# First attention: one set of transposes placed ahead of the next scores, a return load on another queue, one subtraction placed later

**Trace summary.** How to read it: one execution, slowest core, us unless ns; L and a number is a source line. 1 busy time by engine, 2 the same in 40 slices (tenths; PEclk the granted TensorE clock), 3 DMA queues, 4 the chain that set the end, 5 groups by cost and what they waited for, 6 DMA issues and landing times.

```text
span 2673.1 us, 51534 instructions
## 1 busy us (share of the span) xinstructions
PE 2609.2 (98%) x20596; PEld 2393.9 (90%) x20596; DVE 1588.5 (59%) x2587; ACT 1141.9 (43%) x2385; POOL 1026.8 (38%) x846
## 2 busy tenths in 40 slices
PE   8999999999999999999999999999999999999998
PEld 6878777666669999999999999978999999999998
DVE  3234257777554676666667762185277566566775
ACT  4032323666551644444434352086264444443335
POOL 2422010222223387777740021236158777871000
PEclk9999999999999999999999999999999999999999
DMA  7764312310434222323276331100323222238533
GB/s 231 235 178 154 81 48 76 92 33 2 134 101 148 77 90 94 102 90 110 94 251 204 93 91 41 50 7 17 98 65 107 94 94 98 86 103 296 166 93 106
DMA packets 259249, 289.39 MB, mean 108 GB/s; under 512 B 43194, under 2 KB 194927, under 8 KB 257906
## 3 DMA queue, kind: packets, MB, share of 16 engines
q1 hardware_dynamic: 248272, 251.19, 29.9%
q0 software_dynamic: 7616, 30.14, 3.7%
q10 hardware_dynamic: 3122, 4.76, 0.5%
HBM read 219.29 MB, written 73.54 MB: 110 GB/s over the span
## 4 chain that ended last, share of the span: by engine, by line
PE 66%; DVE 4%; POOL 1%; issue 1%; ACT 1%; DMA 1%; SPq 0%; DVEq 0%; POOLq 0%; ACTq 0%
PE ps L2607 32%; PE ps L3180 16%; PE ps L2408 8%; PE ps L2424 3%; PE ps L3518 1%; PE ps L3378 1%; DVE part L2767 1%; PE ps L3499 1%; PE ps L3482 1%; PE ps L2076 1%; PE ps L2064 1%; PE ps L2111 0%; DMA arena<-in_w_gate_up 0%; DVE arena L3607 0%; DVE d_blo L3124 0%
## 5 line engine op out<-in xcount | busy, mean ns | idle before, releaser
L2607 PE MATMUL ps<-part,block_hi 128*128 128x272 f32 x4768 | 791.0, 288 | 7.4 <-POOL block_lo L2895 5.0
L2607 PEld LDWEIGHTS ps<-part,block_hi 128*128 128x128 f32 x4768 | 674.5, 188 | 8.9 <-issue 7.7
L2607 PE MATMUL ps<-part,block_lo 128*128 128x272 f32 x2672 | 530.5, 289 | 0.0
L2895 POOL TENSOR_TENSOR block_lo<-arena,block_hi 128x512 fp32r<-128x512 f32 x296 | 448.7, 1546 | 52.7 <-ACT block_hi L2662 46.2
L2607 PEld LDWEIGHTS ps<-part,block_lo 128*128 128x128 f32 x2672 | 408.6, 189 | 1.0 <-issue 1.0
L3180 PE MATMUL ps<-d_bhi,d_whi 128*128 128x272 f32 x1232 | 255.2, 288 | 1.1 <-POOL d_wlo L3129 0.7
L3180 PE MATMUL ps<-d_blo,d_whi 128*128 128x272 f32 x1232 | 255.2, 288 | 0.0
L3180 PE MATMUL ps<-d_bhi,d_wlo 128*128 128x272 f32 x1232 | 254.5, 288 | 0.0
L2662 ACT CAST block_hi<-arena 128x512 fp32r<-128x512 f32 x296 | 167.1, 618 | 150.8 <-POOL arena L2910 89.3
L3180 PEld LDWEIGHTS ps<-d_bhi,d_whi 128*128 128x128 f32 x1232 | 193.3, 188 | 2.3 <-issue 1.4
L2649 ACT ACTIVATE arena<-arena,cols 128x256 f32<-128x256 f32 x352 | 145.6, 496 | 115.8 <-DMA arena<-in_w_gate_up 115.8
(11 more groups left out here) (529 smaller groups left out, 4952.5 us busy)
## 6 DMA issues: line engine op xcount, KB each, us to landing
arena<-in_w_gate_up SPq DMA_DIRECT2D x176, 256.0 KB, 3.7
spare_sb<-a_keep SPq DMA_DIRECT2D x78, 272.0 KB, 2.9
arena<-a_keep SPq DMA_DIRECT2D x64, 272.0 KB
arena<-in_w_down SPq DMA_DIRECT2D x16, 1024.0 KB, 6.5
a_keep<-arena SPq DMA_DIRECT2D x58, 272.0 KB, 2.2
arena<-in_cache_nsa_slc_kv SPq DMA_DIRECT2D x112, 128.0 KB, 2.5
a_keep<-spare_sb SPq DMA_DIRECT2D x52, 272.0 KB, 2.0
arena<-in_cache_nsa_cmp_kv SPq DMA_DIRECT2D x109, 128.0 KB, 2.2
```

The lines of the kernel that those rows point to most:

```text
L2607: mm = nc.tensor.matmul(ps[:, b + j, 0:QT], y, z[:, j * QT:(j + 1) * QT], start=first and m == 0, stop=last and m == 2)
L2895: p.tensor_tensor(block_of(q, "lo", a), block_f[q % 2]["lo", a], block_of(q, "hi", a).bitcast(F32), ALU.subtract).then_inc(sem("up_lo"), 1)
```

**Old kernel.**

| | before |
|---|---|
| profiled execution: time, span | 2674.8 us, 2673.1 us |
| TensorE (PE) busy, share of the span | 2609.2 us, 98% |
| DVE, ACT, GpSimd busy | 59%, 43%, 38% |
| PE waits from 455 to 695 us (attention), sum | 11.4 us, of which 6.1 us is one wait at the start |
| the 2048 KB of parked rows, issue to landing | 7.9 us |
| the two bias tables (1024 and 640 KB), issue to landing | 10.9 and 11.2 us |
| DVE idle before the first subtraction for T2 in layer 0's feed-forward | 1.54 us, for ACT |
| PE waits for any of these subtractions, whole span | 2.3 us in 4 waits |

**Reference program.**

```
s = einsum('bqgrd,bqgkd->bqgrk', qc, keys) * D ** -0.5 - slopes * dist   # masked: dist >= 0
p = exp(s - max(s)) / sum(exp(s - max(s)))
o = einsum('bqgrk,bqgkd->bqgrd', p, values)
o = g0 * o_cmp + g1 * o_slc + g2 * o_win
...
g, u = split(rmsnorm(x) @ w_gate_up)          # feed-forward, both layers
x = x + (silu(g) * u) @ w_down
```

**Modification.** It has three parts. At each step of the attention, the transposes of chunk 0 of unit n-2 stand ahead of the scores of unit n instead of behind them. The two loads that bring parked key and value rows back go out from ScalarE's queue instead of SyncE's, where they stood ahead of the bias tables. In the feed-forward, the subtraction that makes T2's low parts stands behind the third scaling instead of behind the second.

```diff
@@ front_sp
             sp.wait_ge(sem("keys_tr"), 1)
-            sp.dma_start(kvt[:, 0:PT], kv_kept[:, 0:PT]).then_inc(sem("kv_moved"), 16)
-            sp.dma_start(kvt[0:TS, PT], kv_kept[0:TS, PT]).then_inc(sem("kv_moved"), 16)
             load(sp, "bias_in")
@@ ssm_act
                     act.wait_ge(sem("keys_tr"), 1)
+                    act.dma_start(kvt[:, 0:PT], kv_kept[:, 0:PT]).then_inc(sem("kv_moved"), 16)
+                    act.dma_start(kvt[0:TS, PT], kv_kept[0:TS, PT]).then_inc(sem("kv_moved"), 16)
                     nc.scalar.copy(kW[:, 0:512], ps[:, 3]).then_inc(sem("kt_w"), 1)
@@ attn_pe
             for step in range(n_units + 3):
+                n_turn = len(chunks(step - 2)) if 2 <= step < n_units + 2 else 0
+                base = step // 2 - 1 if step % 2 == 0 and 2 <= step < n_units + 2 else None
+                if n_turn:
+                    turn(step - 2, 0)
                 if step < n_units:
                     score(step)
                 if step == 0:
                     turn_probs()
-                n_turn = len(chunks(step - 2)) if 2 <= step < n_units + 2 else 0
-                base = step // 2 - 1 if step % 2 == 0 and 2 <= step < n_units + 2 else None
-                if n_turn:
-                    turn(step - 2, 0)
                 if base is not None and n_turn < 2:
                     compressed(base)
@@ up_dve
                 v.tensor_tensor(two(dst), banks(0, name), two(rs[n // 2]), ALU.mult).then_inc(sem("up_read"), 1)
-                if n == 1:
-                    for half in "ab":
-                        part_low("T2l" + half, ab(raw["T2"], "ab".index(half)))
                 if n == 2:
                     dve.wait_ge(*read_at(l, 0, "g2"))
                     dve.sem_inc(sem("up_scaled_gate"), 1)
+                    for half in "ab":
+                        part_low("T2l" + half, ab(raw["T2"], "ab".index(half)))
                     for half in "ab":
                         part_low("T3l" + half, ab(raw["T3"], "ab".index(half)))
```

**Estimate beforehand.** The prediction took TensorE as the bound, busy 29.48 us of a 30 us attention stretch. It summed 2673 + 14 (two-chunk steps) + 2 (short units) - 2 (start) = 2687 us, with 2672 to 2697 us in 8 cases of 10.

**After the run.** The kernel now needs 0.99% more time.

The kernel took 2699.93 us (median of six runs, 2697.09 to 2708.79) against 2672.98 us before. The ratio is 1.0099, with a 95% interval from 1.0085 to 1.0113: the change made the kernel slower by about 27 us.

What follows compares the result with a forecast made beforehand.

Steps and rivals of the forecast that it cites:

- the term for the short units: Attention, short units: the exponentials now have less time, which may add 2 us.
- The bound: Attention: TensorE sets the pace, busy 29.48 us of 30, so a new order can win hardly more than half a microsecond.
- The long chain: Largest unit, scores to next scores: four transposes now follow DVE's second copy, so 5.43 us becomes 6.2 us, 0.8 us more.
- Steps with two chunks, 14 us: Attention steps with two chunks and long scores, 24 in all: 0.6 us lost on average, together 14 us.
- The start, 2 us back: Start, where DVE waits 7.50 us for bias tables: on two queues they land earlier, 2 us back.
- T2's subtraction in the feed-forward, nothing: Feed-forward: the subtraction moves within time DVE waited for ACT, and TensorE hardly waits for it; no change.
- The way to a faster kernel: Attention: chunk 1 copies come in time, only the start is won, about 2669 us; faster by over 0.2% had chance 0.09.

**Why the prediction was wrong.**

The direction was right, and so was the mechanism in the steps for which it was worked out. The size was not: 2687 us was forecast, with 2697 as the upper end, and 2699.93 us was measured. The step that failed is the term for the short units, 2 us for later exponentials; the steps of the first five of eight query tiles, which hold these units, lost 10.7 us, mostly to the copy out of a PSUM bank.

The main cause of the slowdown, shown by the runs, is the PSUM bank of the transposes. In each unit of the attention (one head row, query tile and branch) the probabilities are transposed in one chunk of up to four key tiles (short units) or in two. There is one bank for each of two groups, so each chunk of transposes has to wait until the one before is copied out. In the new order TensorE waits 21.9 us in 52 places for DVE's copy, before it was 1.7 us in 4. The new order alone, without the other two parts of the change, took 2699.47 us. With the transposes still ahead of the scores, but DVE copying chunk 0 ahead of its score passes and chunk 1 between them, and TensorE multiplying with the values between chunk 1 and the next transposes, the kernel took 2673.79 us, 0.9997 of the kernel before (0.9985 to 1.0009).

This wait is one that the program asks for by a semaphore: each of the 52 waits ends with a copy. The Trainium skill, page "PSUM — Partial Sum Buffer", section "PSUM bank collisions raise a hardware error", says that the hardware does not stall an access to a bank in use, and its rule is to guard a bank by semaphores; no run here leaves the guard out.

The copy is late where it stands behind a score pass in DVE's order: a chunk whose transposes were done by 616.15 us was copied only at 617.87 us, behind a score pass that began at 617.25 us, after DVE had waited 1.49 us for the scores. The Trainium skill, page "PSUM — Partial Sum Buffer", section "Engine vs sequencer instructions", says that the queues of ScalarE, VectorE and GpSimd are strict first-in-first-out. The trace agrees with these times.

Point by point:

- **The bound.** The forecast took TensorE as the pace setter, with half a microsecond in 30 left to win (29.48 us busy). That held: the kernel that keeps the new order and has lost nearly all of the waits, 2673.79 us, is not measurably faster than the one before.
- **The long chain.** For the largest unit the step was forecast to go from 5.43 to 6.2 us, because the next transposes follow DVE's second score pass and its copy. It went to 6.19 us.
- **Steps with two chunks, 14 us.** The forecast took 24 steps at 0.6 us on average. The steps of the last three of eight query tiles lost 15.2 us together (105.4 to 120.6 us). The sum was nearly right, one half of the reason was missing. The smaller of these steps were to lose less, but those of the window branch lost 0.7 to 0.9 us, the largest 0.8 us. In the window branch DVE is in time, but two chunks for the same bank now follow each other directly, and the copy of 0.56 us between them is exposed. Copying chunk 0 earlier took only 4.2 us off these steps.
- **Short units, 2 us: the step that failed.** The forecast looked there only for the exponentials, which have less time in the new order. The steps of the first five query tiles, which hold all short units, lost 10.7 us (124.6 to 135.3 us). The exponentials ended three waits of 1.4 us in all. The rest is mostly the same bank: with one chunk, the copy stands behind DVE's first score pass, and that pass starts only after the scores. In query tiles 1 to 4 (counted from 0), where the bank was last used by a unit of one chunk, the steps went from 92.6 to 101.9 us, and to 91.4 us with the copy of the first chunk moved ahead of the score passes; that kernel took 2687.16 us. With the new order kept only where the unit before has a single chunk it still took 2689.2 us.
- **The start, 2 us back.** The forecast had the direction right and the size too large. Counted from the first of the loads, DVE's first score pass came after 12.64 us instead of 13.37, so 0.7 us came back: the second bias table was issued earlier, but needed 12.2 us instead of 11.2, as the parked rows moved at the same time. With the new order taken back and the other two parts kept, the kernel took 2673.16 us, 1.0001 of before (0.9984 to 1.0017), which is too wide to show 0.7 us.
- **T2's subtraction in the feed-forward, nothing.** Borne out in the time, by the same run. TensorE's waits for these subtractions fell from 2.3 to 1.2 us, but not through this part: they were 2.4 us with the later subtraction kept and the transposes put back, and 1.2 us with the transposes alone moved.
- **The way to a faster kernel** was that the copies come out in time, as TensorE's own work is as long as DVE's. They do so only when that work lies between two uses of the bank and the copies stand early in DVE's order; the kernel with both took 2673.79 us, and even then was not faster.

The named waits account for some 18 us of the 25.9 us that the attention grew by (23.3 us after, 5.1 us before). Most of the rest stands in TensorE's busy time between the first and the last scores: 218.8 us before, 225.9 us after, for the same work, and 218.5 us in the kernel with both copies early. That this is the first part of the same waits, hidden in the modelled ends of TensorE's busy time, is argued and not shown by a row. What is shown is that the loss goes with the copies.

**What to carry to other kernels.**

When two operations of an in-order engine are swapped, list for each the semaphores it waits on, and ask what now runs between the release and the wait; the work that stood between two uses of a single buffer was what hid the copy. Follow that question through all sizes of the loop, the short ones too, since the small units had the same buffer with less work around it. If a producer moves ahead, its consumer on the other engine usually has to move with it.

**What the runs showed of the hardware.**

Two queues instead of one moved the loads little sooner. On one queue the parked rows took 7.9 us and the last bias table 11.2 us from issue to landing; on two they took 10.6 and 12.2 us. From the first issue to DVE's first pass behind the last landing it was 13.4 us on one queue and 12.6 us on two, and the issuing took 2.6 us on one (455.21 to 457.82 us) and 0.9 on two (456.01 to 456.90). The Trainium skill, page "DMA: Bandwidth & Descriptors", section "Issuing engines are not separate DMA queues", says that transfers run on the same 16 DMA engines whichever engine starts them, and that several issuers save only the time to initiate the transfers. The trace agrees: 0.7 us were saved, and the issuing got shorter by 1.7 us.

The idle gap at the start is followed by a lower clock. TensorE's granted clock was 1.00 from 455 to 463 us; after 6 us without work it was 0.59 on average from 469.1 to 480 us in the kernel before, and 0.54 from 469.8 to 480 us after, a mixture of its two levels, and 1.00 again from 480 us on. The score matmuls of a unit with two key tiles took 1.23 us there and 0.70 us later at 1.00. Both kernels pay this: the four steps behind the gap grew by about as much in the first head row (1.1 us) as in the third (1.2 us), which has no such gap, so it is no part of the difference.
